# Attention outputs by channels: values stationary, turned shares moving, two heads in the column halves of the array

**Trace summary.** How to read it: one execution, slowest core, us unless ns; L and a number is a source line. 1 busy time by engine, 2 the same in 40 slices (tenths; PEclk the granted TensorE clock), 3 DMA queues, 4 the chain that set the end, 5 groups by cost and what they waited for, 6 DMA issues and landing times.

```text
span 1257.5 us, 17586 instructions
## 1 busy us (share of the span) xinstructions
PE 1223.9 (97%) x6864; PEld 1021.7 (81%) x6864; DVE 857.8 (68%) x1452; ACT 706.3 (56%) x1159; POOL 200.2 (16%) x234
## 2 busy tenths in 40 slices
PE   6999999989999999999899999999989999999998
PEld 5878778766888888877688888889879877888887
DVE  5586647663797778675469887777787366765554
ACT  6545565554766656666467666576652334745442
POOL 2084306450000000161110000010045000000000
PEclk9999999999999999999999999999999999999999
DMA  7643335431365554543327555553322224465551
GB/s 268 264 167 135 134 101 190 146 104 65 109 226 201 201 189 180 181 164 101 101 98 277 209 178 184 177 205 132 134 96 72 96 89 179 166 205 189 180 198 67
DMA packets 28578, 199.94 MB, mean 159 GB/s; under 512 B 3200, under 2 KB 3216, under 8 KB 5200
## 3 DMA queue, kind: packets, MB, share of 16 engines
q1 hardware_dynamic: 27504, 194.03, 44.2%
q0 software_dynamic: 848, 4.49, 1.0%
q10 hardware_dynamic: 144, 0.30, 0.1%
HBM read 196.19 MB, written 2.62 MB: 158 GB/s over the span
## 4 chain that ended last, share of the span: by engine, by line
PE 85%; DVE 6%; ACT 4%; POOL 2%; issue 1%; DMA 1%; POOLq 0%; SPq 0%; DVEq 0%; ACTq 0%
PE ps L2084 25%; PE ps L2117 20%; PE ps L2247 17%; PE ps L2251 9%; PE ps L2332 2%; PE ps L2102 2%; DVE wl L1612 2%; POOL small L1195 2%; PE ps L2150 1%; PE ps L2175 1%; PE ps L2190 1%; PE ps L2137 1%; ACT wh L1350 1%; PE ps L2200 1%; PE ps L2192 1%
## 5 line engine op out<-in xcount | busy, mean ns | idle before, releaser
L1612 DVE TENSOR_TENSOR wl<-raw,wh 128x1024 fp32r<-128x1024 f32 (+1 forms) x366 | 441.1, 1232 | 40.3 <-ACT wh L1350 40.3
L1350 ACT ACTIVATE wh<-raw 128x1024 fp32r<-128x1024 f32 (+1 forms) x366 | 373.0, 1049 | 104.6 <-PE ps L2084 63.0
L2084 PE MATMUL ps<-wh,XX 128*128 128x512 f32 (+1 forms) x1056 | 285.3, 403 | 1.5 <-ACT XX L1366 0.8
L2247 PE MATMUL ps<-XX,wh 128*128 128x512 f32 x960 | 239.9, 392 | 0.0
L2084 PEld LDWEIGHTS ps<-wh,XX 128*128 128x128 f32 x1056 | 189.2, 190 | 39.7 <-issue 4.1
L1195 POOL TENSOR_TENSOR small<-small,keep 128x16 f32<-128x16 f32 (+2 forms) x36 | 84.5, 2347 | 785.8 <-DVE small L1625 460.5
L2247 PEld LDWEIGHTS ps<-XX,wh 128*128 128x128 f32 x960 | 174.1, 189 | 32.1
L2084 PE MATMUL ps<-wl,XX 128*128 128x512 f32 (+1 forms) x528 | 142.1, 391 | 1.8 <-DVE wl L1612 1.6
L2251 PEld LDWEIGHTS ps<-XX,wl 128*128 128x128 f32 x960 | 130.7, 190 | 11.3 <-DVE wl L1612 2.1
L2251 PE MATMUL ps<-XX,wl 128*128 128x256 f32 x960 | 134.2, 283 | 1.2 <-DVE wl L1612 1.2
L2117 PE MATMUL ps<-wh,HH 128*128 128x512 f32 x392 | 123.7, 397 | 1.5 <-ACT HH L1417 1.5
(11 more groups left out here) (225 smaller groups left out, 1339.7 us busy)
## 6 DMA issues: line engine op xcount, KB each, us to landing
raw<-in_w SPq DMA_DIRECT2D x181, 1024.0 KB, 4.9
scr<-arena POOLq DMA_DIRECT2D x1, 1536.0 KB, 9.4
raw<-in_w SPq DMA_DIRECT2D x2, 528.0 KB, 4.0
x<-in_xr SPq DMA_DIRECT2D x2, 512.0 KB, 6.5
x<-in_x SPq DMA_DIRECT2D x2, 512.0 KB, 8.1
arena<-scr POOLq DMA_DIRECT2D x1, 1024.0 KB, 11.9
out<-x SPq DMA_DIRECT2D x4, 256.0 KB, 2.4
arena<-in_c POOLq DMA_DIRECT2D x1, 908.0 KB, 5.1
```

The lines of the kernel that those rows point to most:

```text
L1350: s.activation(K.wh[n % RING][:, o], K.raw[n % RAW][:, o], ACT.Copy).then_inc(S["hi"], 1)
L1612: v.tensor_tensor(K.wl[n % RING][:, o], K.raw[n % RAW][:, o], K.wh[n % RING][:, o].bitcast(F32), ALU.subtract).then_inc(S["lo"], 1)
L2084: e = pe.matmul(o, xa[:, 4 * si + j, t], wt[:, j, :], start=i == 0 and si == 0, stop=i == 11 and si == 1, skip_group_check=True)
L2247: e = pe.matmul(K.bank[b], h[:, k, cols], K.XX[:, k], start=k == 0, stop=False, skip_group_check=True)
```

**Starting point.**

| | before |
|---|---|
| three runs, median (lowest to highest) | 1258.42 us (1258.21 to 1258.72) |
| the profiled execution, its time | 1259.61 us |
| its span, first to last instruction | 1257.5 us |
| mean granted TensorE clock | 0.998 of full |
| busy: PE, PEld | 1223.9, 1021.7 us |
| busy: DVE, ACT, POOL | 857.8, 706.3, 200.2 us |

**Reference program.**

```python
# A, mixer_dilated: 16 heads of 64; three dilated causal windows g, joined by their softmax denominators
outs, maxes, dens = band_attention(q[:, g], k[:, g], v[:, g], dil, window)   # for each g
wgt = d * jnp.exp(m - m.max(axis=0)); wgt = wgt / wgt.sum(axis=0)
attn = jnp.einsum('gsh,gshd->shd', wgt, o);  x = x + attn @ a_w_o
# B, mixer_moba: with 256 tokens only the query's own block is left, so 16 causal heads of 64
p = softmax(where(causal, q @ k.T * 0.125, -inf));  x = x + (p @ v) @ b_w_o
# C: 8 sliding-window heads on 2 key/value heads, with a bias and a sink in the denominator,
# beside a gated delta-rule branch
denom = p.sum(-1) + exp(sink - m);  y_swa = (p / denom) @ v
merged = g0 * (y_dn @ w_branch_dn) + g1 * (y_swa @ w_branch_swa);  x = x + merged @ w_out
```

**Change tried.** The shares are divided by their sum before they are turned: a new step `weigh` on DVE (the reciprocal, a wait for DVE's own write, then one multiplication of 128x384 in A, or two of about 128x128 and 128x256 in B and C). `turn` on PE waits for it. `pv` now serves two items, j for items 2j and 2j+1: the values are stationary (64 columns each), the turned shares move (128 to 256 columns), and the two heads go to output partitions 0 to 63 and 64 to 127, matmul by matmul in alternation. The outcome stands by channels, so ACT copies it straight into `HH` and DVE subtracts straight into `HL`. `att_turn`, `swa_turn`, the buffers `att` and `Aout` and the two further pump steps of `finish` go. Rows of `w_branch_swa_2` are laid out in the new order of heads.

```diff
     def attention(self, a, hg, ready, values):
...
-            if i > lag:
-                k = base + i - lag - 1
-                self.add("pv", a, k, self.pt((a.name, "pv", k)))
+            if i > lag and (i - lag) % 2 == 0:
+                j = (base + i - lag - 1) // 2
+                last = j % a.pairs == a.pairs - 1
+                self.add("pv", a, j, self.pt((a.name, "pv", j)), self.chunk((a.name, j // a.pairs)) if last else None)
             if a.halves:
                 if i < n:
                     self.add("scores", a, base + i)
+                if 1 <= i <= n:
+                    self.add("weigh", a, base + i - 1)
                 yield
...
                 if i < n:
                     self.add("scores", a, base + i)
+                if 2 <= i <= n + 1:
+                    self.add("weigh", a, base + i - 2)
             yield
-        yield from finish()
+        self.over.add((a.name, hg))
+        yield
...
# scalar_program
     def turn(a, k, p):
         W.wait_ge(S["pt"], p + 1)
         if k >= 2:
-            W.wait_ge(S["pt"], at[a.name, "pv", k - 2] + 1)
+            W.wait_ge(S["pt"], at[a.name, "pv", (k - 2) // 2] + 1)
         s.activation(a.PTb[k % 2], K.bank[6 + p % 2][:, 0:384], ACT.Copy).then_inc(a.S["pa"], 1)
+    def pv(a, j, p, chunk):
+        sem, _ = gathered(S, a, j, chunk)[0]
+        W.wait_ge(S["pt"], p + 1)
+        s.activation(a.place(j)(K.HH), of_pair(a, K.bank[6 + p % 2]), ACT.Copy).then_inc(sem, 1)
...
# vector_program
+    def weigh(a, k):
...
+        W.wait_ge(a.S["ex"], k + 1)
+        v.reciprocal(rd, den).then_inc(S["v_own"], 1)
+        W.wait_ge(S["v_own"], own.up())
+        for i in range(a.parts):
+            o = p[:, sp[i]:sp[i + 1]]
+            t = v.tensor_scalar(o, o, rd[:, i:i + 1], None, ALU.mult)
+        t.then_inc(a.S["rd"], 1)
+    def pv(a, j, p, chunk):
+        (high, n), (low, _) = gathered(S, a, j, chunk)
         W.wait_ge(S["pt"], p + 1)
-        v.tensor_tensor(a.target(k), o, rd, ALU.mult).then_inc(a.S["on"], 1)
+        W.wait_ge(high, n)
+        v.tensor_tensor(a.place(j)(K.HL), of_pair(a, K.bank[6 + p % 2]), a.place(j)(K.HH).bitcast(F32), ALU.subtract).then_inc(low, 1)
...
# tensor_program
     def turn(a, k, p):
-        W.wait_ge(a.S["ex"], k + 1)
+        W.wait_ge(a.S["rd"], k + 1)
...
+    def pv(a, j, p, chunk):
+        b, ks = 6 + p % 2, (2 * j, 2 * j + 1)
+        if a.last_alone(2 * j):
             claim(b)
             warm(b, 1)
+        W.wait_ge(a.S["pa"], 2 * j + 2)
+        def add(k, values, cols, keys, first):
+            o = K.bank[b][64 * (k % 2):64 * (k % 2) + 64, cols]
+            return pe.matmul(o, values, a.PTb[k % 2][:, keys], start=first, stop=not first, skip_group_check=True)
         if a.halves:
+            for i in range(2):
+                for k in ks:
+                    add(k, a.values(k)[0][i], slice(0, P), slice(i * P, i * P + P), i == 0)
+            for x in range(2):
+                for k in ks:
+                    t = add(k, a.stacks(k)[x], slice(64 * x, 64 * x + 64), slice(SEQ + 64 * x, SEQ + 64 * x + 64), False)
+        else:
+            for k in ks:
+                add(k, a.values(k)[1][0], slice(0, SEQ), slice(0, SEQ), True)
+            for k in ks:
+                t = add(k, a.values(k)[1][1], slice(P, SEQ), slice(SEQ, 384), False)
```

More of the change, by code:

```diff
@@ L542, in need @@
                 return [len(units) * hg + j for j in a.needs(a.head(i))]
[L544 to L550, removed]
+            return self.attention(a, hg, lambda i: all((n, 1) in turned for n in need(i)), lambda: vals[hg // 2] == ng)
         for what, i in order(ng):
@@ L681, in band_q @@
             self.hiq.append(go())
[L683 to L689, removed]
         def conv(i, u, p):
@@ L708, in solve @@
         def solve():
-            while len(silu) < 3 or "yswa" not in out:
+            while len(silu) < 3 or ("swa", 0) not in out:
                 yield
@@ L777, in third @@
         band_q(u, p)
-        self.loq.append(self.attention(a, 0, lambda i: {"qT", "kT"} <= out, lambda: True, finish))
+        self.loq.append(self.attention(a, 0, lambda i: {"qT", "kT"} <= out, lambda: True))
         for i in range(3):
@@ L866, in by_head, with gathered, of_pair @@
     return t[:, 0:2, tt, :, d][:, ::1 if g0 < g1 else -1].rearrange("p g s d -> p s g d")
[L869 to L880, removed]
+def gathered(S, a, j, chunk):
+    if chunk is None:
+        n = j - j // a.pairs + 1
+        return (a.S["oh"], n), (a.S["on"], n)
+    return (S["hh"], chunk + 1), (S["hl"], chunk + 1)
+def of_pair(a, bank):
+    return bank[:, 0:P].rearrange("p (x i) -> p x i", x=2) if a.halves else bank[:, 0:SEQ]
 class Arena:
@@ L964, in stacks, with place @@
         return [a.VS[:, 2 * tt + x, hc:hc + 64] for x in range(2)]
-    def target(k):
-        hg, h, tts = item(k)
-        return a.att[hg % 2][:, tts[0]:tts[-1] + 1, 64 * h:64 * h + 64]
+    a.pairs = 4 if ng == 3 else 2
+    def place(j):
+        k, kk = 2 * j, 2 * (j // a.pairs) + (j % a.pairs) // (a.pairs // 2)
+        if ng == 1:
+            return lambda t: t[:, kk, :]
+        (tt,) = item(k)[2]
+        return lambda t: t[:, kk, :].rearrange("p (i r) -> p r i", r=4)[:, 2 * tt:2 * tt + 2, :]
     def masks(k):
@@ L974, in mixer_views @@
     a.last_alone = lambda k: k >= 4 * a.per - (7 if ng == 3 else 4)
-    a.segs, a.pieces, a.values, a.stacks, a.target, a.masks = segs, pieces, values, stacks, target, masks
+    a.segs, a.pieces, a.values, a.stacks, a.place, a.masks = segs, pieces, values, stacks, place, masks
     a.base = lambda k: 2048 + 512 * (k % 2)
     a.spans = lambda k: [0, 384] if ng == 3 else [0, 128, 384]
-    a.S = {s: sem(f"{name}_{s}") for s in ("v", "sq", "early", "sum", "rs", "qn", "rot", "mul", "rope", "qkT", "tab", "sc", "mk", "ex", "pa", "rd", "on")}
+    a.S = {s: sem(f"{name}_{s}") for s in ("v", "sq", "early", "sum", "rs", "qn", "rot", "mul", "rope", "qkT", "tab", "sc", "mk", "ex", "pa", "rd", "oh", "on")}
     a.S["table"] = K.S["t" + name]
@@ L1042, in third_views @@
     a.values = lambda k: [[c.SKV[:, b, 128 + 64 * (k % 2):192 + 64 * (k % 2)] for b in range(tt + 1)] for tt in range(2)]
[L1043 removed]
+    a.pairs, a.place = 2, lambda j: lambda t: t[:, 4 + j, :]
     a.masks = lambda k: [c.B[:, head(k), 128:257], c.B[:, head(k), 0:257]]
     a.spans = lambda k: [0, 129, 386]
[L1047 removed]
+    a.S = {s: sem(f"swa_{s}") for s in ("sc", "mk", "ex", "pa", "rd", "oh", "on")}
     a.q_ready = lambda k: [(c.S["bq_a"], 4), (c.S["sa"], 7)]
@@ L1587, in scalar_program @@
     share = dict(hi=hi, square=square, high=high, v_out=v_out, qk_square=qk_square, qk_turn=qk_turn, exps=exps, turn=turn, up_add=up_add,
-                 att_turn=lambda a, hg, p, k: turned_high(p, 2 * hg, by_residue if a.halves else chunk_of), swa_turn=lambda c, j, p, k: turned_high(p, 4 + 2 * j),
+                 pv=pv,
                  dn_turn=lambda c, j, p, k: turned_high(p, 2 * j), m_turn=lambda c, j, p, k: turned_high(p, 2 * j),
@@ L2018, in vector_program @@
     share = dict(lo=lo, residual=residual, root=root, scale=scale, low=low, mixer_tables=mixer_tables, qk_sum=qk_sum, qk_rope=qk_rope,
-                 scores=scores, turn=turn, pv=pv, up_add=up_add, up0=up0, up1=up1, up2=up2, up4=up4,
-                 att_turn=lambda a, hg, p, k: turned_low(p, 2 * hg, k, by_residue if a.halves else chunk_of), swa_turn=lambda c, j, p, k: turned_low(p, 4 + 2 * j, k),
+                 scores=scores, weigh=weigh, pv=pv, up_add=up_add, up0=up0, up1=up1, up2=up2, up4=up4,
                  dn_turn=lambda c, j, p, k: turned_low(p, 2 * j, k), m_turn=lambda c, j, p, k: turned_low(p, 2 * j, k),
```

76 lines of the change are left out of this document (22 added, 54 removed).

**Estimate beforehand.** PE, busy 97% of the span, was taken as the bound. Terms -10.6 - 5.2 - 2.1 + 0 - 1.4 + 0.5 = -18.8 us on the profiled 1259.6 gave 1240.8, the median 1.2 lower: 1239.8 us, range 1233 to 1252.

**Outcome.** The kernel now needs 1.0% less time.

The changed kernel takes 1244.98 us, the median of 4 executions (1242.9 to 1246.36); the kernel before takes 1258.32 (1257.49 to 1258.72). The ratio is 0.9895, 95% interval 0.988 to 0.991: 13.3 us faster. The forecast was 1239.8, so 5.2 us of the expected gain did not come. The profiled execution of the changed kernel took 1242.9 us with a span of 1240.7; it is the fastest of the four.

What follows compares the result with a forecast made beforehand.

Steps and rivals of the forecast that it cites:

- the likeliest case: Whole kernel: the forecast of 1239.8 us and its surroundings, 1236 to 1244, chance 0.50.
- given back in part: Above all C and the ends: DVE's and ACT's added work makes turns and copies late; 1248 us, chance 0.24.
- A's stream, -10.6: A among projections: paired pv saves 0.7 us a pair, 9.3 us in all; three att_turn removed give 1.3.
- The cover: A's stream: DVE idle a third, four portions between exp and turn, so the added DVE work costs nothing.
- A's end, -5.2: Latency chain at A's end, from pv to first projection using HL: 18.2 us before, 13.0 after.
- B, -2.1 and 0: B's stream gains 2.1 us from six pairs and three output turns; B's end 0, between -1 and +1.
- the ring: Each pair ties PE, ACT and DVE: HH before HL before the bank is free; argued for 1248 us, chance 0.24.
- the turn moves from 616.1 to 617.7: B's end: item 12's weigh queues behind item 14's mask-adds on DVE, delaying the turn; 7.5 us then to the projection.
- C, -1.4: C's attention: four pairs at 0.13 us give 0.5, two swa_turn of 0.44 us removed give the rest.
- I charge these 13 us with nothing in the stream: A's stream: DVE's net added work of 13 us or a little more is priced at no time.
- the slower rival: PE's wait for rd: a 1.2 us weight split before each pair's second weigh, 34 us against 18.8; 1274 us, chance 0.07.
- No overlap: Column halves do not overlap at 128 and more columns: a pair in A takes 1.6 us; 1258.7 us, chance 0.09.

Runs made afterwards that it cites:

- experiment 1: Changed kernel with a pair's matmuls of values issued head by head instead of in alternation: 1253.75 us, ratio to before 0.9957.
- Experiment 5: Changed kernel with only A in the new form, B's and C's attention as before the change: 1243.82 us, ratio to before 0.9876.
- experiment 2: Changed kernel with the division of the shares left out altogether, PE's turn waiting for the exp as before: 1236.65 us, ratio to before 0.9824.

**Why the prediction was right, and where it was wrong.**

The direction and the range held; the likeliest case did not, and some of the agreement inside the sum is luck, named below. It had its surroundings at 1236 to 1244, and PE's waits for the division are 11.5 us, above the 5 us that were to speak for the second case, "given back in part" at 1248. The result lies between the two, and by mechanism it is the second case.

**A's stream, -10.6: measured -9.5, of which 9.0 are the change's.** The pair was priced 0.85 us and takes 0.82. The 0.12 us per start in one half (0.11 here) and the overlap read from four short matmuls carried over to 128 columns, as the start times in experiment 1 show. The cover held: no turn waits for the division here. Of the 1.6 us that are missing, a pair waits 1.5 us for ACT's copy, where one pv waited 0.7 before, and the scores wait 0.9 for ACT's L1396, its copy of the turned queries and keys. Five times a `qk_turn` (L2140) that follows a turn at once costs 0.3 us more than before, also in the kernel without the division: with no pv between the two, ACT's copy out of the same bank is not quite over, as the timeline at 99 us reads. The shorter wait for POOL gives 1.9 back. These come to 1.4 us (0.8 + 0.9 + 1.6 - 1.9), so little is left without a place.

**A's end, -5.2: measured -5.0, in part by luck.** The chain has the links that were listed, but from the pair of items 24 and 25 at 279.25 to the projection at 293.21 it takes 14.0 us, not 13.0. Some links are longer than priced (HL 0.38 instead of 0.3, turn 0.56 instead of 0.33), and the last evictions, priced 0.7 us, were not what ended it: the 1.06 us of matmuls without use were. They were in the code before and after, and the forecast passed over them. In return the pair starts 1 us sooner than the forecast counted from, since a turn and 0.7 us of matmuls without use stood ahead of the old pv at 289.73.

**B, -2.1 and 0: measured +0.4 and -2.6, in sum -2.2.** Experiment 5 bears the sum out (1.1 to 2.4 us), but both steps failed and made up for each other, which is luck. The pair itself is cheaper than priced (0.80 us against 0.86 to 0.93). In the stream the division costs 2.5 us (experiment 2), one new wait of 1.6 us is for the subtraction L1718 before the bank comes free, the ring that the rival named, and one of 1.3 us for ACT's copy; the old waits of 1.3 us for L1716 and 0.8 for L1417 there are gone. At the end, "the turn moves from 616.1 to 617.7" was wrong in direction: the turn of item 12 comes at 600.0, which with the shift of 14.1 ahead of it is 614.1 in the time of the kernel before. A portion of projections (598.5 to 600.0) lies between the scores of item 14 and this turn and covers its division. The waits came at the turns of items 13 and 15 instead (1.8 and 1.2 us), so that from the first turn to the projection it takes 9.0 us and not 7.5. Why the portions fall differently there was not tried.

**C, -1.4: measured +1.6 in the traces.** This is the step that failed outright. It counted PE's instructions where the profile said that ACT and DVE are at their fullest. The new wait puts DVE's queue between exponential and turn; the turns wait 4.3 us there. Taking the division out gives 1.8 us back, and the old form gives 1.7 (1.5 at full clock). Nor were the 1.4 us there to be had without the division: the gain is then 0.2.

**The division.** Priced 0.36 us for 384 elements and 0.51 for B's and C's two, it measured 0.466 and 0.64 (0.348 + 0.299, and 0.349 + 0.290): the bounds of 0.20 to 0.43 came from rows with a constant factor, and this one takes a column. In sum 30.4 us instead of 23.8; the subtractions, 388 and 423 ns, came to 11.3 instead of 9.7. With both, DVE's +13 became +20. The Trainium skill, "VectorE: DVE Perf Modes", "The perf-mode tier table (the rule you actually need)", has one tier for a `tensor_scalar` of f32 in SBUF (2048 elements in 1227 ns); the forms with a constant agree with it here (361 - 227 ns for 256 elements more, 0.52 ns each), those with a column are slower at every size (466 - 299, 0.65 ns each).

**"I charge these 13 us with nothing in the stream."** This sentence, with the 0.5 us for small delays, is the costliest. The division's whole effect is 7.1 us in the traces (8.3 in the medians). The forecast had it for 0.6 us three times at A's end, 1.6 at B's end and 0.5 elsewhere, 3.9 in all. For A's stream, from which the row of DVE's idle third was taken, the sentence is right: the division costs nothing there. At A's end it costs 1.1 us, in B 4.2 and in C 1.8. An idle third of DVE is an average; the turn comes at one moment, and what stands in front of it then is a split of 1.2 us or two mask-adds. That was the mechanism of the slower rival (1274), at its full dose on half the turns. It happened on 13 turns of 56, for 0.9 us each.

**Busy times.** PE fell by 25.6 us where 15 to 20 were to show it right, DVE rose by 20 where 10 to 18 were: the form does more for PE and costs more on DVE than was said.

**No overlap (1258.7).** It falls by the start times: the matmuls of the two halves run at once. What a pair would take without it, 1.6 us in the forecast, no run shows; the order head by head, at 1.30 us in A and 0.81 in B, still overlaps.

**The sum.** At full clock the change gains about 14.7 us against 18.8 forecast. The stretches of the table, without the clock but with the 0.5 us from the start of the program, sum to -15.1: A 1.3 short (-14.5 against -15.8), B as forecast, C 3.0 short, and 0.5 back that were charged for delays. The other 1.1 us of the miss are clock, which the forecast did not price: the forecast took the median 1.2 us under the profiled execution, because that one had a half-clock stretch, while the changed kernel's profiled execution had none and its median lies 2.1 above it.

**What to carry to other kernels.**

When an operation moves from behind a matmul to in front of it, it is no longer enough that its engine has idle time on average: look at what that engine has queued at the moment the matmul comes due, stage by stage, and price the wait of a fraction of the turns at one such queue entry. Here the same form gained 14 us in a stage with slack and lost 1.5 in one where ACT and DVE were full, so such a change is worth deciding for each stage. Two heads in the column halves pay if their matmuls stand close to each other in the order: with eight instructions to a head, alternation takes 0.82 us a pair and head by head 1.30; with four it makes no difference (0.80 and 0.81).

A sum that comes out right does not show that its terms are: B's -2.2 was made of two steps that each missed by some 2.5 us. Cutting the measured time where the forecast cuts it is what shows this.

**What the hardware showed beside what was expected.**

- In f32, 16 matmul instructions of 64 stationary columns in alternating column halves take 0.82 us, in the order head by head 1.30 us, with the same operands and outputs; 8 of them, of 256 and 128 moving columns, take 0.80 and 0.81. In the order head by head the first matmul in the other half overtakes three instructions.
- DVE's multiplication in place by a column of scalars takes 466, 348 and 299 ns for 384, 256 and 128 elements; by a constant 361, 286 and 227.
- One wait of PE of 2.5 us, the same in all kernels, is followed in some executions by 3.4 us at half the clock and in others by none. It costs 1.6 us, about as much as the old form gains in C.
